# Hybrid pool / S5 / MoE decoder step: the samples' input rows move into the first block, the state-space tables load earlier, the scans go by halves of chunks

## The chip, the cores and the metric

The kernel runs on one core of one Trainium2 chip. The metric is the device time of one execution in microseconds, as the median of three runs. Engines are named as in the profile: PE (TensorE), PEld (its weight loads), DVE (VectorE), ACT (ScalarE), POOL (GpSimd), and SP, whose queue SPq issues most DMAs.

## What is computed

One layer of a decoder for 2048 prompt rows and 64 sample rows (8 sequences of 8 tokens), width 1024, all in float32. Only its first half matters here:

```python
mod = silu(c) @ w_ada + b_ada                      # shifts, scales, gates
h = modulate(rmsnorm(x, norm1_g), sh1, sc1)
u = h @ w_in                                       # 1024 columns
pool_out = pool_mixer(u[..., :512], ...)           # trailing means, per-group map
ssm_out  = ssm_mixer(u[..., 512:], ...)            # 32 groups of 16 channels, 64 complex states each
# ssm: h[t] = lambda * h[t-1] + B u[t];  y[t] = Re(C h[t]) + D u[t];  then gelu and a GLU
x = x + g1 * (concat(pool_out, ssm_out) @ w_out)   # then norm, MoE with top-2 of 16 experts, norm
```

## The kernel before

The kernel is a row of stages, each a block with a barrier at its end: `front`, `mixers`, `glu`, `out_projection`, `routing`, `experts`, `final_norm`. The change touches the first two. There is no scheduler: each engine runs its part of a stage in the order in which the code is written, and semaphores tie the engines together.

**`front`** first makes the modulation vectors: eight products of the conditioning with 1 MB slices of `w_ada` (L431), which arrive by DMA. Then it goes over the prompt in four blocks (b) of 512 rows. Each block has eight steps (m), one per 128 columns of `w_in`. A step is a product of 24 matmuls of 128x512 (each operand split into a high and a low part, `matmul3`, L112 to L114) into one of two banks of `psM`; then a part of the second half of `w_ada` (L443); and at some steps a transpose of a table chunk (L479, at m = 1 and 5), a pooling product (L503, at m = 2, 3, 4, 6), a kernel product (L491, at m = 4 and 7), and transposes for the next block (L453). ACT evacuates each product (`evac`). For m below 4 it goes to the pooling buffer, for the others to `ust`, from where SP stores it to `u_d` in DRAM with eight DMAs. A product may start when the evacuation two steps back is done. ACT's `pooled_out` of a pooling product is written behind the evacuation of the following step, and the next pooling product waits for it.

While this runs, DVE makes tables for the state-space part in eight chunks: WB, whose transposes are VB and go to `vb_d`; CL, to `cl_d`; and the convolution kernel inside a chunk of 8 tokens, `kk_d`. After the four blocks the 64 sample rows follow: their two products of 24 matmuls, a transposition, and 33 stores to DRAM.

**`mixers`** works on chunks of STEP = 8 tokens; the prompt has PCH = 256 chunks, with the 8 sample sequences NCH = 264. It loads U (all of `u_d`, 4.3 MB), VB, CL and the kernel T. The V products (L1043) give each chunk's input to the state, for 16 pairs of groups. DVE builds a table E of phases by doubling (L1130 to L1135). Then, in a loop of eight passes over two pairs each, DVE turns the inputs by E (L1160 to L1165), scans them over the 256 chunks (L1171) and turns them back (L1174 to L1179), and counts `h_ready` up by one. PE makes an output product Y for each of 32 groups: T times U (L1056) and CL times H, twice (L1058). ACT applies gelu and stores. The gate is

```python
for g in range(G):
    p, g2 = divmod(g, 2)
    pe.wait_ge(s["h_ready"], g // 4 + 1)
```

## Time and profile before

| what | us |
|---|---|
| median of three runs | 1396.2 |
| lowest, highest | 1390.39, 1398.18 |
| the profiled execution's own time | 1395.92 |
| its span, first to last instruction | 1394.1 |

All times below count from the start of the span. The time outside the span is 1.8 us. `front` lasts until 348.8, `mixers` until the first load of `glu` at 508.35. The names of the two stages stand ahead of the tiles in each row (`front_psM`, `mixers_H`).
### The profile page before, as it was taken

The numbers are of one execution on the slowest core, as the hardware profiler recorded it, in microseconds if no ns is written. First come the engines' busy times: TensorE is split into PE (matmuls) and PEld (weight loads), VectorE is DVE, ScalarE is ACT, GpSimd is POOL, SyncE is SP. The second block draws the span as 40 slices with busy tenths as digits, with TensorE's granted clock in tenths as the row PEclk, the third lists the DMA queues.
The fourth block names the chain that finished last, engine by engine and source line by source line (L and its number), as shares of the span: only waits on it lengthen the run. The fifth ranks groups of instructions, "written<-read, shape, count | busy, mean of one in ns | idle before, by whom it ended". The sixth has DMA issues, their size and how long they took to land. (4 is left out here: it accounts for less than half of the span.)

```text
span 1394.1 us, 18232 instructions
## 1 busy us (share of the span) xinstructions
PE 1145.1 (82%) x5387; PEld 861.2 (62%) x5388; DVE 754.9 (54%) x1246; ACT 476.8 (34%) x700; POOL 258.4 (19%) x322
## 2 busy tenths in 40 slices
PE   4789999993669948879999991399999999999910
PEld 0567676762335526658888881378778777787710
DVE  3844645530988714535444546746566656565326
ACT  2523333210411113313242322145465554544315
POOL 0251524420210000000000000113333233233200
PEclk9899999997655558889999995689999999999955
DMA  9725363432911157465434425368889987775459
GB/s 337 241 88 173 119 189 113 124 108 42 307 34 43 40 124 186 117 183 182 168 133 169 147 104 197 93 209 222 238 222 279 259 238 199 197 203 108 90 162 396
DMA packets 174281, 236.48 MB, mean 170 GB/s; under 512 B 71143, under 2 KB 130743, under 8 KB 172679
## 3 DMA queue, kind: packets, MB, share of 16 engines
q1 hardware_dynamic: 149833, 172.06, 38.3%
q0 software_dynamic: 13840, 50.60, 15.5%
q10 hardware_dynamic: 10566, 13.29, 2.9%
q8 instruction: 22, 0.36, 0.1%
q14 instruction: 20, 0.16, 0.0%
HBM read 164.00 MB, written 72.04 MB: 169 GB/s over the span
## 5 line engine op out<-in xcount | busy, mean ns | idle before, releaser
L112 PE MATMUL experts_psGU<-weights_we_hi,experts_x_hi 128*128 (+1 forms) x344 | 144.8, 421 | 8.5 <-DVE experts_x_lo L2044 6.7
L114 PE MATMUL experts_psGU<-weights_we_lo,experts_x_hi 128*128 (+1 forms) x344 | 137.8, 400 | 0.0
L113 PE MATMUL experts_psGU<-weights_we_hi,experts_x_lo 128*128 (+1 forms) x344 | 137.4, 399 | 0.0
L112 PE MATMUL out_projection_psO<-all_wo_hi,out_projection_m_hi 128*128 128x512 f32 x272 | 110.5, 406 | 9.7 <-DVE out_projection_m_lo L1477 9.7
L112 PE MATMUL front_psM<-front_hT_hi,front_w_hi 128*128 128x512 f32 x256 | 105.7, 413 | 3.4 <-DVE front_w_lo L819 3.4
L113 PE MATMUL out_projection_psO<-all_wo_hi,out_projection_m_lo 128*128 128x512 f32 x272 | 107.3, 394 | 0.0
L114 PE MATMUL out_projection_psO<-all_wo_lo,out_projection_m_hi 128*128 128x512 f32 x272 | 107.3, 394 | 0.0
L113 PE MATMUL front_psM<-front_hT_hi,front_w_lo 128*128 128x512 f32 x256 | 101.2, 395 | 0.0
L114 PE MATMUL front_psM<-front_hT_lo,front_w_hi 128*128 128x512 f32 x256 | 100.8, 394 | 0.0
L1940 POOL DMA_INDIRECT acc_d<-experts_o_sb,experts_to_col x43 | 71.0, 1650 | 153.1 <-issue 72.6
L112 PEld LDWEIGHTS experts_psGU<-weights_we_hi,experts_x_hi 128*128 128x128 f32 x344 | 65.7, 191 | 34.3 <-issue 22.3
L2044 DVE TENSOR_TENSOR experts_x_lo<-experts_psX,experts_x_hi 128x1024 fp32r<-128x1024 f32 x44 | 53.9, 1225 | 45.2 <-ACT experts_x_hi L1976 45.2
L114 PEld LDWEIGHTS experts_psGU<-weights_we_lo,experts_x_hi 128*128 128x128 f32 x344 | 65.5, 191 | 15.7
L112 PE MATMUL experts_psD<-weights_wd_hi,experts_hT_hi 128*128 x172 | 72.3, 420 | 1.9 <-DVE experts_hT_lo L2056 1.9
L113 PEld LDWEIGHTS experts_psGU<-weights_we_hi,experts_x_lo 128*128 128x128 f32 x344 | 65.9, 192 | 12.3
L2034 DVE TENSOR_TENSOR weights_we_lo<-weights_we_raw,weights_we_hi (+1 forms) x60 | 71.0, 1224 | 0.0
L113 PE MATMUL experts_psD<-weights_wd_hi,experts_hT_lo 128*128 x172 | 68.6, 399 | 0.0
L114 PE MATMUL experts_psD<-weights_wd_lo,experts_hT_hi 128*128 x172 | 68.4, 398 | 0.0
L1058 PE MATMUL mixers_psX<-mixers_H,mixers_CL 64*128 64x264 f32 x128 | 68.0, 685 | 0.0
L2063 DVE TENSOR_TENSOR experts_o_sb<-experts_psD,experts_g2r 128x1024 f32<-128x1024 f32 x43 | 52.7, 1225 | 27.1 <-PE experts_psD L114 27.1
L1976 ACT CAST experts_x_hi<-experts_psX 128x1024 fp32r<-128x1024 f32 x44 | 44.7, 1016 | 63.8 <-DMA experts_g<-mod_d 42.8
L2050 DVE SCALAR_TENSOR_TENSOR experts_hid<-experts_sg_e,all_gate,experts_psGU 128x256 f32<-128x256 f32 x43 | 20.6, 480 | 83.7 <-ACT experts_sg_e L1982 83.7
(403 smaller groups left out, 2341.4 us busy)
## 6 DMA issues: line engine op xcount, KB each, us to landing
front_raw<-in_w_ada SPq DMA_DIRECT2D x32, 512.0 KB, 4.0
weights_we_raw<-in_exp_w_gate SPq DMA_DIRECT2D x16, 1024.0 KB
weights_we_raw<-in_exp_w_up SPq DMA_DIRECT2D x16, 1024.0 KB
weights_wd_raw<-in_exp_w_down SPq DMA_DIRECT2D x16, 1024.0 KB, 13.1
front_raw<-in_w_ada SPq DMA_DIRECT2D x8, 1024.0 KB, 12.2
front_xraw<-in_x_prompt SPq DMA_DIRECT2D x4, 2048.0 KB, 9.7
out_projection_mixf<-mix_d SPq DMA_DIRECT2D x16, 512.0 KB
out_projection_xt<-in_x_prompt SPq DMA_DIRECT2D x16, 512.0 KB, 3.6
```

The source lines that it names most:

```text
L112: pe.matmul(out, l_hi, r_hi, start=start, stop=False)
L113: pe.matmul(out, l_lo, r_hi, start=False, stop=False)
L114: return pe.matmul(out, l_hi, r_lo, start=False, stop=stop)
L1058: mm = pe.matmul(x, CL[r, i, p, GH:], H[r, i, p, 0:NCH], start=False, stop=i == 1)
L1940: pool.indirect_dma_start(acc_d, bass.IndirectOffsetOnAxis(tc[:, u, :], 0), osb[:, u, :], None, compute_op=ALU.add).then_inc(added, 16)
L1976: act.copy(x_hi[:, u], psX[:].rearrange("p (k n) -> p k n", k=KD)).then_inc(xhi, 1)
L2034: dve.tensor_tensor(w_lo[:, u, q, :], wraw[:, u, q, :], w_hi[:, u, q, :].bitcast(F32), ALU.subtract).then_inc(wlo, 1)
L2044: dve.tensor_tensor(x_lo[:, u], psX[:].rearrange("p (k n) -> p k n", k=KD), x_hi[:, u].bitcast(F32), ALU.subtract).then_inc(xlo, 1)
L2050: dve.scalar_tensor_tensor(out=hid[:, u, :], in0=sg[:], scalar=R.gate[:, bass.ds(t, 1)], in1=psG[:, u, FH:2 * FH], op0=ALU.mult, op1=ALU.m ...
L2063: dve.tensor_tensor(osb[:, u, :], psD[:], g2r[:, u, :], ALU.mult).then_inc(oev, 1)
```

## The change

1. **Samples in the first block.** `x_smp` is loaded behind the first block's rows, normalised, transposed and modulated before the first product (`sample_split`). `sample_product(0)` stands ahead of the first product, `sample_product(1)` behind it, the transposition behind the second. Their 33 stores to DRAM are issued at b = 0, m = 2 (one) and m = 3 (32). The block for the samples at the end is gone.
2. **Loads begin in the last block.** U and VB lie where buffers of `front` become free before the last block. `fetch`, at b = 3, m = 0, loads the first 200 chunks of U and six eighths of VB; the last two VB chunks are written straight into VB; each step's part of the last block is read back by `last_load`. `mixers` loads neither any more.
3. **State-space inputs earlier.** C and B are loaded ahead of `w_ada`; B comes as 16 rows of 8 KB and is transposed by 32 PE transposes, in place of a load with 64-byte pieces.
4. **Scans by halves.** E covers 128 chunks (HC), not 256. The scans take four pairs (QP) at a time, 4 x 129 elements in one instruction; `rho` is zero in the first column of each pair's segment, so that the state carried in restarts each segment. The first half of the chunks is done for all four sets of pairs, then the second half. The Fori loop is written out.
5. **Kernel products tiled.** The four 16-column products of a chunk go to four 32-column parts of the array, without the semaphore between the halves.

```diff
+        U = k.over("U", [P, G, NCH], "junk")
+        VB = k.over("VB", [P, 2, PAIRS, P], "junk", skip=G * NCH * 4)
...
+                for i, n in enumerate(("ssm_c_re", "ssm_c_im")):
+                    sp.dma_start(crow[:, i, :].rearrange("h (g p) -> h g p", g=G),
+                                 a[n][0].rearrange("g h p -> h g p")).then_inc(s["c3_in"], 16)
+                for i, n in enumerate(("ssm_b_re", "ssm_b_im")):
+                    sp.dma_start(brow[:, i, :], a[n][0].rearrange("(k g) p h -> k (g p h)", g=2)).then_inc(s["b3_in"], 16)
...
+                def sample_store(m):
+                    sp.wait_ge(s["s_ev"], m + 1)
+                    if m == 0:
+                        sp.dma_start(u_pool[:, BUF:BUF + TS].rearrange("(m p) n -> p m n", p=P),
+                                     ust[:, 0, 0:QH * TS].rearrange("p (m n) -> p m n", m=QH)).then_inc(s["s_out"], 16)
...
+                        for q in range(QH):
+                            for i in range(STEP):
+                                c0 = q * TS + i * NSEQ
+                                sp.dma_start(u_v[i, q * GB:(q + 1) * GB, :, 0:NSEQ], ust[:, 1, c0:c0 + NSEQ]
+                                             ).then_inc(s["s_out"], 16)
...
+                def last_load(m):
+                    gs = slice((m - QH) * GB, (m - QH + 1) * GB)
+                    sp.wait_ge(ust_out[m % 2], 16 * STEP * (2 * (NBLK - 1) + (m - QH) // 2 + 1))
+                    sp.dma_start(U[:, gs, NCH - CB:NCH], u_d[:, gs, NCH - CB:NCH]).then_inc(s["u_last"], 16)
...
+                    c1 = NSEQ + (NBLK - 1) * CB
+                    sp.dma_start(U[:, :, 0:c1], u_d[:, :, 0:c1]).then_inc(s["u_last"], 16)
+                    sp.wait_ge(tst_out[1], 16 * VB_KEEP)
+                    sp.dma_start(VB[:, :, 0:VB_KEEP * CP, :], vb_d[:, :, 0:VB_KEEP * CP, :]).then_inc(s["vb_out"], 16)
...
+                        if b == 0 and m in (2, 3):
+                            sample_store(m - 2)
+                        if m == 0 and b + 1 == NBLK:
+                            fetch()
...
-                    for g2 in range(2):
-                        r = slice(NS * g2, NS * g2 + NS)
-                        if g2:
-                            pe.wait_ge(s["kk_half"], c + 1)
...
+                            for g2 in range(2):
+                                r, o0 = slice(NS * g2, NS * g2 + NS), CR * (2 * j + g2)
+                                mm = pe.matmul(x[o0:o0 + GH, 0:P], Bb[r, i, c * CP + j, :], CL[r, i, j, 0:P],
+                                               start=i == 0, stop=i == 1)
...
+                        if b == 0 and m == QH:
+                            act.wait_ge(s["s_out"], S_OUT)
...
-                    pe.wait_ge(s["h_ready"], g // 4 + 1)
+                    pe.wait_ge(s["h_ready"], PAIRS // QP + p // QP + 1)
...
-                for j in range(LOG_CH):
+                for j in range(LOG_CH - 1):
...
+                for half in range(2):
+                    c0 = NSEQ + 1 + half * HC
+                    for q in range(PAIRS // QP):
+                        ks = slice(q * QP, (q + 1) * QP)
...
+                        dve.tensor_copy(vt[:, :, :, 0], H[:, :, ks, c0 - 1])
```

The SP queue in the first block, before, from the adaLN loads (`front_raw`) of steps 0 to 3 to the eight stores of `ust` at m = 4:

```order
L291 DMA front_raw_69<-in_w_ada 128x1024 [waits fr_ada2_mm,fr_u_evac] x4
L310 DMA vb_d<-front_tst 256x1x256 [waits fr_x_evac]
L321 DMA cl_d<-front_CLst 256x1x288 [waits fr_cl_ready]
L343 DMA u_d<-front_ust 8x16x64 [waits fr_u_evac]
L343 DMA u_d<-front_ust 8x16x64 x7
L291 DMA front_raw_69<-in_w_ada 128x1024 [waits fr_ada2_mm]
L343 DMA u_d<-front_ust 8x16x64 [waits fr_u_evac]
```

After, from the adaLN load of step 3 on (`L362` is the store of the samples' rows):

```order
L315 DMA front_raw_74<-in_w_ada 128x1024 [waits fr_ada2_mm,fr_u_evac]
L362 DMA u_d<-front_ust 8x16x8 [waits fr_s_ev]
L362 DMA u_d<-front_ust 8x16x8 x31
L336 DMA vb_d<-front_tst 256x1x256 [waits fr_x_evac]
L346 DMA cl_d<-front_CLst 256x1x288 [waits fr_cl_ready]
L395 DMA u_d<-front_ust 8x16x64 [waits fr_u_evac]
L395 DMA u_d<-front_ust 8x16x64 x7
L315 DMA front_raw_74<-in_w_ada 128x1024 [waits fr_ada2_mm]
```

The 32 stores of the samples stand ahead of the table stores and of m = 4's own stores.

ACT at step m = 3 and 4 of the first block, before (`front_hf` is the modulation for the next block, `front_ust` the evacuation of m = 4, `front_pst` a pooling product's):

```order
L579 ACTIVATE front_hf<-front_psT,front_B_95,front_A_94 128x512 [waits fr_lo_done,fr_t_done] x2
L591 COPY front_ust<-front_psM 128x64x8 [waits fr_mm_done]
L607 ACTIVATE front_pst<-front_psC,front_pscale 128x512 [waits fr_p_out,fr_p_mm]
L609 DMA mix_d<-front_pst 128x512 [waits fr_p_evac]
```

After:

```order
L659 ACTIVATE front_hf<-front_psT,front_B_106,front_A_105 128x512 [waits fr_hs_lo,fr_lo_done,fr_t_done]
L659 ACTIVATE front_hf<-front_psT,front_B_106,front_A_105 128x512 [waits fr_lo_done,fr_t_done]
L673 COPY front_ust<-front_psM 128x64x8 [waits fr_s_out,fr_mm_done]
L689 ACTIVATE front_pst<-front_psC,front_pscale 128x512 [waits fr_p_out,fr_p_mm]
L691 DMA mix_d<-front_pst 128x512 [waits fr_p_evac]
```

The evacuation of m = 4 now waits for `fr_s_out`, which all 33 stores of the samples count up, and the pooling evacuation stands behind it.

The end of `front` on the SP queue, before:

```order
L310 DMA vb_d<-front_tst 256x1x256 [waits fr_x_evac]
L321 DMA cl_d<-front_CLst 256x1x288 [waits fr_cl_ready]
L364 DMA u_pool<-front_tail 128x4x15 [waits fr_tail_ok]
L305 DMA mod_d<-front_modA 9x256 [waits fr_a2_ev]
L305 DMA mod_d<-front_modA 9x256 x3
L316 DMA kk_d<-front_tst 16x512 [waits fr_kk_add]
L368 DMA u_pool<-front_ust 128x4x64 [waits fr_u_evac]
L374 DMA u_d<-front_ust 8x16x8 [waits fr_u_evac]
L374 DMA u_d<-front_ust 8x16x8 x31
L245 UNCONDITIONAL_BRANCH [waits fr_tst_out0,fr_mod_out1,fr_tst_out1,fr_mod_out0,fr_ust_out0,fr_cl_out,fr_ust_out1,fr_p_out,fr_tail_out]
```

After:

```order
L368 DMA front_U<-u_d 128x8x64 [waits fr_ust_out0]
L336 DMA front_VB<-front_tst 128x2x256 [waits fr_x_evac]
L346 DMA cl_d<-front_CLst 256x1x288 [waits fr_cl_ready]
L422 DMA u_pool<-front_tail 128x4x15 [waits fr_tail_ok]
L329 DMA mod_d<-front_modA 9x256 [waits fr_a2_ev]
L329 DMA mod_d<-front_modA 9x256 x3
L342 DMA kk_d<-front_tst 16x128 [waits fr_kk_add]
L342 DMA kk_d<-front_tst 16x128 x3
L368 DMA front_U<-u_d 128x8x64 [waits fr_mod_out1,fr_tst_out0,fr_mod_out0,fr_tst_out1,fr_cl_out,fr_ust_out1,fr_p_out,fr_tail_out]
L265 UNCONDITIONAL_BRANCH [waits fr_vb_out,fr_u_last]
```

The samples' 33 stores are gone from there. The last read of U waits for all table and modulation stores.

DVE in the scans, before, from the turned inputs to the scans of one pass (there are eight passes):

```order
L1163 TENSOR_TENSOR mixers_rt<-mixers_H,mixers_E 128x512
L65 ISA
L1164 TENSOR_TENSOR mixers_H<-mixers_rt 128x2x256 [waits m_dve_step]
L1165 TENSOR_TENSOR mixers_H<-mixers_rt 128x2x256
L65 REGISTER_ALU
L1171 ISA [waits m_dve_step]
L1171 SCALAR_TENSOR_TENSOR mixers_rt<-tables_sm,mixers_H 128x256
L65 REGISTER_ALU
L1171 SCALAR_TENSOR_TENSOR mixers_rt<-tables_sm,mixers_H 128x256 [waits m_dve_step]
L65 REGISTER_ALU
```

After, from the products with E to the products that turn back, of the first of eight sets:

```order
L1271 TENSOR_TENSOR mixers_rt<-mixers_H,mixers_E 128x512
L1272 TENSOR_TENSOR mixers_rt<-mixers_H,mixers_E 128x512
L1273 TENSOR_TENSOR mixers_rt<-mixers_H,mixers_E 128x512
L1274 COPY mixers_vt<-mixers_H 128x8 [waits m_dve_step]
L1275 TENSOR_TENSOR mixers_vt<-mixers_rt 128x4x128
L1276 TENSOR_TENSOR mixers_vt<-mixers_rt 128x4x128
L1278 SCALAR_TENSOR_TENSOR mixers_gt<-mixers_rho,mixers_vt 128x516 [waits m_dve_step]
L1278 SCALAR_TENSOR_TENSOR mixers_gt<-mixers_rho,mixers_vt 128x516
L1284 TENSOR_TENSOR mixers_rt<-mixers_gt,mixers_E 128x512 [waits m_dve_step]
L1285 TENSOR_TENSOR mixers_rt<-mixers_gt,mixers_E 128x512
```

A set has the same 12 operations of 512 elements, one small copy more, and two scans of 516 elements where four of 256 stood.

## Rows read from the trace of the kernel before

**Rows 1.** Windows by stage: start:end, length, engines' busy times, granted clock, DMA share, GB/s.

```profile
0.00:52.00 52.00, 27.01 (x143) 11.13 (x144) 25.34 (x85) 20.72 (x31) 1.15 (x9) 0.92 0.89 309
52.00:88.00 36.00, 30.72 (x136) 22.35 (x137) 26.06 (x75) 10.52 (x18) 17.29 (x20) 0.88 0.40 134
88.00:312.00 224.00, 216.70 (x1170) 156.16 (x1169) 109.05 (x303) 65.17 (x101) 86.66 (x88) 1.00 0.46 139
...
398.00:502.00 104.00, 103.65 (x194) 53.45 (x195) 74.53 (x121) 12.17 (x32) 0.00 (x0) 0.50 0.15 40
```

**Rows 2.** Timeline of TensorE at the start, start and duration in microseconds.

```profile
33.66 1.93 PE L431 MATMUL front_psA<-front_raw,front_cT 128*32 128x512 f32 x8 [2.63 <-DMA front_raw<-in_w_ada]
...
52.29 0.76 PE L112 MATMUL front_psM<-front_hT_hi,front_w_hi 128*128 128x512 f32 x1 [3.37 <-DVE front_w_lo L819]
...
60.23 0.64 PE L443 MATMUL front_psA<-front_raw,front_cT 128*32 128x256 f32 x8
...
66.47 0.64 PE L443 MATMUL front_psA<-front_raw,front_cT 128*32 128x256 f32 x8
```

**Rows 3.** Timeline of VectorE, the splitting of the first activations.

```profile
39.47 0.69 DVE L813 TENSOR_TENSOR front_hT_lo<-front_hf,front_hT_hi 128x512 fp32r<-128x512 f32 x1
```

**Rows 4.** Groups by form, TensorE: busy us, mean ns | idle before.

```profile
L112 PE MATMUL front_psM<-front_w_hi,front_hT_hi 128*64 128x512 f32 x16 | 6.3, 396 | 0.0
```

**Rows 5.** Timeline of TensorE, the first transpose of WB.

```profile
71.30 1.09 PE L479 MATMUL front_psX<-all_ident,front_WB 128*128 128x128 f32 x4 [4.20 <-DVEq L765]
```

**Rows 6.** Timeline of ScalarE in the first block, two evacuations.

```profile
85.95 0.59 ACT L587 COPY front_zu<-front_psM 128x512 f32<-128x512 f32 x1 [6.03 <-PE front_psM L114]
...
94.75 1.04 ACT L591 COPY front_ust<-front_psM 128x512 f32<-128x512 f32 x1 [4.46 <-PE front_psM L114]
```

**Rows 7.** Timeline of TensorE, a pooling product in the first block.

```profile
96.42 1.10 PE L503 MATMUL front_psC<-front_pooled,front_pw 128*128 128x512 f32 x2 [1.14 <-ACT front_pst L607]
```

**Rows 8.** Timeline of the SP queue from the end of the first stage to the mixers.

```profile
320.94 0.31 SPq L316 DMA_DIRECT2D kk_d<-front_tst  x1
327.62 19.52 SPq L374 DMA_DIRECT2D u_d<-front_ust  x32
348.84 0.36 SPq L956 DMA_DIRECT2D mixers_sprow<-in_state_pool  x1
```

**Rows 9.** Groups by form on TensorE: kernel products and V products.

```profile
L1043 PE MATMUL mixers_psX<-mixers_U,mixers_VB 128*64 128x264 f32 x128 | 17.4, 442 | 10.1 <-DMA mixers_VB<-vb_d 10.1
...
L491 PE MATMUL front_psX<-front_CLst,front_Bb 64*16 64x128 f32 x128 | 16.7, 270 | 0.5
```

**Rows 10.** A window of the mixers' load, columns as in rows 1.

```profile
365.00:383.00 18.00, 17.75 (x132) 10.64 (x132) 17.86 (x16) 13.96 (x64) 0.00 (x0) 0.83 1.07 323
```

**Rows 11.** Timeline of TensorE, an adaLN product in the last block.

```profile
277.50 0.64 PE L443 MATMUL front_psA<-front_raw,front_cT 128*32 128x256 f32 x8
```

**Rows 12.** Timeline of VectorE in the mixers, the table E and its end.

```profile
348.87 3.51 DVE L1137 COPY mixers_E<-tables_ph 128x16 f32<-128x16 f32 x1 [22.88 <-PEq L245]
...
364.40 1.22 DVE L1130 TENSOR_TENSOR mixers_rt<-mixers_E,tables_ph 128x1024 f32<-128x1024 f32 x1
...
386.04 0.56 DVE L1149 COPY mixers_H<-mixers_h 128x128 f32<-128x128 f32 x2
```

**Rows 13.** Timeline of VectorE in the mixers, second pass of the scan loop.

```profile
398.94 0.69 DVE L1160 TENSOR_TENSOR mixers_rt<-mixers_H,mixers_E 128x512 f32 x1 [0.91 <-DVE mixers_H L1179]
...
409.31 0.68 DVE L1179 TENSOR_TENSOR mixers_H<-mixers_rt 128x512 f32 x1
...
410.82 0.69 DVE L1160 TENSOR_TENSOR mixers_rt<-mixers_H,mixers_E 128x512 f32 x1 [0.82 <-DVE mixers_H L1179]
```

**Rows 14.** Groups by form on VectorE: the scans.

```profile
L1171 DVE TENSOR_TENSOR_SCAN mixers_rt<-tables_sm,mixers_H 128x256 f32 x32 | 22.1, 691 | 4.8 <-DVE mixers_rt L1171 2.1 <-DVE mixers_H L1165 0.3
```

**Rows 15.** Timeline of TensorE in the mixers, first and last output product.

```profile
398.35 1.22 PE L1056 MATMUL mixers_psX<-mixers_U,mixers_T 128*128 128x264 f32 x2 [8.67 <-DVEq L1180]
...
501.79 0.60 PE L1062 MATMUL mixers_psX<-all_ident,mixers_H 128*16 128x128 f32 x2
```

More of the change, by code:

```diff
@@ L451, in turn @@
                         pe.wait_ge(s["hf_done"], 8 * b + t - 1)
+                    if b == 1 and t == 0:
+                        pe.wait_ge(s["s_ev"], 2)
                     for j in range(tiles):
@@ L516, in _ @@
                 mm.then_inc(s["x_fill"], 1)
+                pe.wait_ge(s["c3_in"], 32)
+                x = fill(1)
+                for i in range(2):
+                    for p in range(PAIRS):
+                        c0 = (i * PAIRS + p) * GH
+                        mm = pe.transpose(x[:, c0:c0 + GH], crow[:, i, p * P:(p + 1) * P], idt[0:GH, 0:GH])
+                mm.then_inc(s["x_fill"], 1)
+                pe.wait_ge(s["b3_in"], 32)
+                x = fill(2)
+                for i in range(2):
+                    for h in range(GH):
+                        c0 = (i * GH + h) * PAIRS
+                        mm = pe.transpose(x[:, c0:c0 + PAIRS], brow[:, i, :].rearrange("k (q h) -> k h q", h=GH)[:, h],
+                                          idt[0:PAIRS, 0:PAIRS])
+                mm.then_inc(s["x_fill"], 1)
                 for t in range(2, NA):
@@ L520, in _ @@
                     turn(0, t, P, TPB)
+                pe.wait_ge(s["xs_norm"], 1)
+                for t in range(KD):
+                    mm = pe.transpose(psM[:, 0, t * TS:(t + 1) * TS], x_smp[:, t * P:(t + 1) * P], idt[0:TS, 0:TS])
+                mm.then_inc(s["xs_turn"], 1)
                 pe.wait_ge(s["mod_sb"], 1)
@@ L536, in _ @@
                         ada_second(8 * b + m)
+                        if b == 0 and m == 0:
+                            pe.wait_ge(s["w_l"], 8)
+                            pe.wait_ge(s["us_done"], 1)
+                            sample_product(1)
+                        if b == 0 and m == 1:
+                            sample_turn()
                         if m in VB_AT:
@@ L592, in evac, with table @@
                                  psM[:, m % 2, :].rearrange("p (c s) -> p c s", s=STEP)).then_inc(s["u_evac"], 1)
-                def table(f, rows):
+                def table(f, w, parts):
                     act.wait_ge(s["x_fill"], f + 1)
                     if f >= FILL0 + 2:
-                        act.wait_ge(tst_out[f % 2], 16 * ((f - FILL0) // 2))
-                    act.copy(tst[0:rows, f % 2, :], psX[0:rows, f % 2, :]).then_inc(s["x_evac"], 1)
+                        act.wait_ge(tst_out[f % 2], 16 * parts * ((f - FILL0) // 2))
+                    act.copy(tst[:, f % 2, 0:w], psX[:, f % 2, 0:w]).then_inc(s["x_evac"], 1)
                 def pooled_out(b, q):
@@ L614, in _ @@
                 act.copy(sm[:, 0:3, :].rearrange("p a k -> p (a k)"), psX[:, 0, 0:3 * PAIRS]).then_inc(s["x_evac"], 1)
+                act.wait_ge(s["x_fill"], 2)
+                act.copy(C[:].rearrange("p a k h -> p (a k h)"), psX[:, 1, :]).then_inc(s["x_evac"], 1)
+                act.wait_ge(s["x_fill"], 3)
+                for i in range(2):
+                    ins = act.copy(B[:, i].rearrange("p k h -> p h k"),
+                                   psX[:, 0, i * GH * PAIRS:(i + 1) * GH * PAIRS].rearrange("p (h k) -> p h k", h=GH))
+                ins.then_inc(s["x_evac"], 1)
                 act.wait_ge(s["arg"], 1)
@@ L635, in _ @@
                                 norm(b + 1, P, TPB)
[L636 to L637 removed]
                         if m - 1 in VB_AT:
[L639 removed]
+                            table(vb_fill(2 * b + VB_AT[m - 1]), BLK, 1)
                         if m - 1 in POOL_AT:
@@ L943, in mixers @@
         s = {n: k.sem("m_" + n) for n in names}
-        u_in = [k.sem(f"m_u_in{i}") for i in range(2)]
         y_out = [k.sem(f"m_y_out{i}") for i in range(2)]
@@ L964, in _ @@
                              allow_slow_non_contiguous=True).then_inc(s["pw_in"], 16)
-                for h in range(2):
-                    sp.dma_start(U[:, h * GH:(h + 1) * GH, :], u_d[:, h * GH:(h + 1) * GH, :]).then_inc(u_in[h], 16)
-                    ks = slice(h * PAIRS // 2, (h + 1) * PAIRS // 2)
-                    sp.dma_start(VB[:, :, ks, :], vb_d[:, :, ks, :]).then_inc(u_in[h], 16)
                 for i in range(2):
```

353 lines of the change are left out of this document (194 added, 159 removed).

## The prediction

> **What bounds the kernel now.** I read the windows by stage first [rows 1]. From 88 to 312, in the blocks of the first stage, PE is busy 216.7 of 224 us at full clock: PE's own program is the path. Ahead of that, the opening is loads (DMA share 0.89, 309 GB/s) and then a chain from the last adaLN product at 33.66 to the first input product at 52.29, which waits for DVE's `w_lo` [rows 2]. Behind the blocks, the SP queue alone works: 32 small stores take 19.52 us to issue, and the mixers begin at 348.84 [rows 8]. In the mixers DVE is the path until the first output product: table E until 386.04, then one pass of the scan loop, and PE starts at 398.35 after a wait for DVE [rows 12, 15]. From there PE is the path: 103.65 busy of 104 us, at a granted clock of 0.50 all the way [rows 1]. So the mixers' length is "time until the first Y" (49.5 us) plus 103.4 us (398.35 to 501.79) [rows 8, 15]. DVE's passes, 11.88 us each (398.94 to 410.82), already run ahead of PE, which takes 103.4 / 8 = 12.9 us for the four groups of a pass [rows 13]. A change to the scans is worth only what it does to the *first* Y.
>
> **The opening.** C, B (0.26 MB each) and the samples' rows (0.26 MB) now come ahead of the last adaLN slices: 0.79 MB at 309 GB/s is 2.5 us [rows 1]. C's pieces are 256 B and may go slower; I take 3, with 2 and 8 as ends. The early transposes of C and B fall where PE waits for slices anyway. The eight transposes of the samples come right ahead of those of the modulation: 1 us. `sample_split` stands between DVE's last split and `w_lo`: three operations of 0.69 [rows 3], a cast, two small copies and their waits, 3 us. Together **+7**.
>
> **The samples in block 0.** Their two products have weights of 64 columns, but the same 512 moving columns and the same 396 ns [rows 4], so each costs as much as any product: 60.23 to 66.47 less the 0.6 of the adaLN part is 5.6 [rows 2]. Two and the transposition: +11.7. The wait of 4.20 for WB at 71.30 is covered by them [rows 5], and about 1 us of slow clock after that wait goes too (52 to 88 has a mean clock of 0.88 [rows 1]). **+6.5**.
>
> **The new wait.** The 32 stores are now issued at step 3 of block 0, and ACT's evacuation of step 4 waits until all have landed. The trace has both prices: 19.52 us of issue, and at most 1.7 us from its end (347.14) to the next stage's first DMA [rows 8]. With 0.5 us for the adaLN load ahead of them, that evacuation starts 21.7 us after the one of step 3. Before it came 8.8 us after it (85.95 to 94.75) [rows 6]. Behind it on ACT stands the pooling evacuation, for which PE's next pooling product already waits 1.14 us [rows 7]; PE has nothing else to do, so the 12.9 us arrive on PE in full. After 14 us without work its clock should be low again, as at 52.29, where adaLN part and product took 60.23 - 52.29 = 7.9 us against 5.6: +2.3 [rows 2]. **+15**, between 0 (if the stores issue faster than before) and 18.
>
> **Kernel products.** 128 records take 16.7 us for 128 columns each: 1.02 ns a column [rows 9]. The only rows with two column parts of the array in turn are the V products: 17.4 us for 128 records of 264 columns at clock 0.83 [rows 9, 10], 0.43 ns a column at full clock. At that pace 9.6 us go; the ends are 0 (the parts don't overlap) and 14 (all four do). **-9**. Kernel stores go from one to four DMAs, 0.31 each [rows 8]; SP has room in the blocks. The samples' transposes in block 3: **-1**.
>
> **The fetch.** 4.9 MB at 323 GB/s [rows 10] are 15 us on the DMA engines from step 0 of block 3. Queued behind it on SP is the adaLN slice that PE wants at the fourth step (277.50 in the old trace [rows 11]), 20 us after that point; it just fits. **+1.5**, between 0 and 8. What this fetch and E's shorter table free in the mixers is not the load as such: V products were done before DVE was [rows 10, 12].
>
> **The end of the first stage.** Before: last kernel store at 320.94, mixers at 348.84 [rows 8]. Now the queue has four kernel stores (until 322.2), waits for them to land (1.7), reads the last part of U (0.5 and another 1.7), and ends: 326.7 in the old scale. **-22**. With 7 + 6.5 + 15 - 9 - 1 + 1.5 = +20 from above, the mixers start at 348.8 + 20 - 22 = 346.8.
>
> **Until the first Y.** E is built by doubling. Up to 32 wide it takes as long as before: 364.40 - 348.87 = 15.5 us. Its three pieces of 1024 elements took 21.6 (to 386.04) [rows 12]; one level of that size is left, in two halves, 7.7. `rho` is a copy of 2048 elements; 1024 take 1.2 and I take 2.3. With 0.5 for H's head the scans begin 26 us after the start (before: 37.7). A set costs what the pass cost without its loop, 398.94 to 409.99 = 11.05 [rows 13], less scans: a scan of 256 takes 691 ns [rows 14], one of 516 about 1.39 us, so two take 2.8 where four and their waits took 3.25; plus 0.15 for the copy: 10.7 (ends 9.8 and 11.5). Now the gate: a group waits for `4 + p // 4 + 1`, so the first Y needs set **five** of eight (the whole first half, then one set of the second), where it needed pass one. First Y: 26 + 5 x 10.7 + 0.3 = 79.8 us after the start, against 49.5: **+30**. Later sets come each 10.7, and PE takes 26 us for the eight groups of one: no further wait, and no gain.
>
> **Sum.** 20 - 22 + 30 = +28 on the span of 1394.1; with 1.8 outside it, 1395.9 + 28 = **1424 us**. The profiled execution (1395.92) and the median (1396.2) agree within 0.3. From `glu` on nothing changes.
>
> **Rivals.**
> *The output products run at full clock.* They would begin at 426.6 and take 51.7 instead of 103.4; the last set ends at 346.8 + 26 + 85.6 = 458.4, and eight groups after it take 12.9, so PE ends at 478.3, not 501.8: 1395.9 - 23.5 = 1372, faster. For it: the V products, the same data type, ran at a mean of 0.83 [rows 10]. Against: 104 us of these very products without a pause stayed at 0.50 [rows 1], they started after a wait then, and will again. It decides once about half of them run fast. Chance 0.06.
> The Trainium skill ("TensorE: Matmul & The Clock Gate", Part 1) says that sustained matmul activity releases the half-rate clock. By that rule the result would be the 1372 above; the row at 0.50 contradicts it for this stream, so I go by the row.
> *The stores of the samples don't stall PE*, because they issue faster in the middle of the stage: 1424 - 15 = 1409, still slower. Against it: the same 32 DMAs of the same shape, in one queue. Chance 0.12.
> *Loads collide.* The fetch holds SP or delays slices and stores, or C's small pieces hold the first adaLN slices: +6 to +14, 1430 to 1438. For it: the load share in the opening is already 0.89 [rows 1]. Chance 0.14.
> *The mixers' gain is larger than I see* (a set at 9.8, kernel products at their best): 1424 - 4.5 - 5 = 1414. Chance 0.10.
> *As forecast*, 1416 to 1431: 0.58.
>
> **The numbers.** 0.06 for faster lies below 1380. Errors of several terms in one direction could bring it to within 7 us of 1396: 0.07, and below that 0.02 more. About 0.5% (7 us) is what a measurement of this kernel can tell from no change; the three runs span 7.8. Faster 0.08, same 0.07, slower 0.85. The range goes from 1403, below the rival without the stall, to 1438.
>
> **What would show it.** Right: an ACT wait of 13 to 17 us on `u_d` stores near 108, with PE idle there; mixers from about 347; a PE wait of some 45 us for DVE ending near 426 with `h_ready` at five; 32 groups at 3.23 us and clock 0.50; an end near 530. Wrong: PE clock at 1.00 in the output products; a wait of DVE on the V products; kernel products still at 2.1 us for 16 records; first input product later than 62.

## The result, and the profile after

The changed kernel took **1425.0 us** (median of 4 runs, 1423.7 to 1426.4), the kernel before 1394.1 (4 runs, 1390.4 to 1398.2): a ratio of 1.022 with a 95% interval of 1.020 to 1.024. It is slower by 31 us; the forecast was 1424, slower by 28. The profiled execution took 1425.4 us with a span of 1423.6. Sizes that are read from traces compare one profiled execution with another, and stretches of the same program differ between executions: in three kernels whose first stage is the same, the change, e1 and e6 below, the mixers began at 352.5, 348.7 and 349.5. From the last output product to the end of the span, where no edit of this document reaches, the nine kernels with the output products as they were took 885.7 (e3) to 892.3 us (the kernel before).

The windows by stage of the changed kernel, columns as in [rows 1]:

```profile
0.00:58.00 58.00, 31.45 (x183) 16.55 (x184) 26.62 (x92) 23.84 (x37) 1.19 (x10) 0.86 0.91 321
58.00:110.00 52.00, 48.02 (x232) 32.92 (x232) 34.19 (x84) 12.81 (x23) 23.40 (x27) 0.93 0.22 66
110.00:322.00 212.00, 188.99 (x1055) 136.44 (x1055) 99.07 (x258) 57.75 (x92) 79.60 (x82) 0.95 0.52 159
...
352.00:430.00 78.00, 19.69 (x150) 12.63 (x151) 75.33 (x132) 18.10 (x73) 13.83 (x20) 0.63 0.28 61
430.00:534.00 104.00, 104.00 (x195) 53.77 (x196) 31.98 (x53) 12.48 (x32) 0.00 (x0) 0.50 0.15 41
```

PE is the path in the blocks as before, but idle for 23 of 212 us in the third window. Then comes the new long gap: in the 78 us from 352 to 430 DVE is busy 75.3 and PE 19.7. The last window is the one that [rows 1] ends with, the same 104 us at clock 0.50, only later.

TensorE's timeline, first the opening and block 0, then block 3, then the first output product; `[9.81 <-DVE ...]` is the idle time before and what ended it:

```profile
38.26 1.94 PE L483 MATMUL front_psA<-front_raw,front_cT 128*32 128x512 f32 x8 [1.37 <-DMA front_raw<-in_w_ada]
60.71 0.66 PE L117 MATMUL front_psC<-front_w_hi,front_hs_hi 128*64 128x512 f32 x1 [9.81 <-DVE front_w_lo L934]
85.69 0.64 PE L495 MATMUL front_psA<-front_raw,front_cT 128*32 128x256 f32 x8
124.10 2.05 PE L571 MATMUL front_psC<-front_pooled,front_pw 128*128 128x512 f32 x2 [14.58 <-ACT front_pst L689]
303.22 0.64 PE L495 MATMUL front_psA<-front_raw,front_cT 128*32 128x256 f32 x8 [2.61 <-DMA front_raw<-in_w_ada]
430.00 1.22 PE L1160 MATMUL mixers_psX<-front_U,mixers_T 128*128 128x264 f32 x2 [49.00 <-DVEq L1290]
```

The last adaLN slice is used 4.6 us later than in [rows 2], the first product comes 8.4 later, the adaLN part of step 1 19.2. The pooling product with the wait of 14.58 is that of [rows 7], 27.7 us later. The same wait seen from the queue and from ScalarE:

```profile
101.19 19.98 SPq L362 DMA_DIRECT2D u_d<-front_ust  x32
```

```profile
100.17 0.59 ACT L667 COPY front_zu<-front_psM 128x512 f32<-128x512 f32 x1 [6.03 <-PE front_psM L119]
...
122.46 1.02 ACT L673 COPY front_ust<-front_psM 128x512 f32<-128x512 f32 x1 [17.95 <-DMA u_d<-front_ust]
```

Between these two evacuations lie 22.3 us, where [rows 6] have 8.8. TensorE's row names ScalarE as what PE waited for; ScalarE's own row names the DMA, and only the queue's row shows that it is 32 stores. A wait is followed back until something was busy all along.

The end of the first stage in the SP queue, and the first scans on VectorE:

```profile
345.81 2.15 SPq L342 DMA_DIRECT2D kk_d<-front_tst  x4
349.20 0.38 SPq L368 DMA_DIRECT2D front_U<-u_d  x1
352.52 0.36 SPq L1066 DMA_DIRECT2D mixers_sprow<-in_state_pool  x1
```

```profile
375.93 1.39 DVE L1252 COPY mixers_rho<-tables_sm 128x2048 f32<-128x2048 f32 x1
...
377.97 0.71 DVE L1270 TENSOR_TENSOR mixers_rt<-mixers_H,mixers_E 128x512 f32<-128x512 f32 x1
...
382.24 2.36 DVE L1278 TENSOR_TENSOR_SCAN mixers_gt<-mixers_rho,mixers_vt 128x516 f32<-128x516 f32 x2
...
450.44 0.69 DVE L1270 TENSOR_TENSOR mixers_rt<-mixers_H,mixers_E 128x512 f32<-128x512 f32 x1
```

From 377.97 to 450.44 are seven units of the scan, 10.35 us each. Five of them end at 429.7, and PE starts at 430.00.

### The profile page after: what moved, and what is told of

It reads as the page before. It is cut to its first block and busy times, and to the rows that moved or that the text cites. A ratio compares the mean times of both kernels' runs of the same rounds, so it can differ in the third digit from the quotient of the medians.

```text
span 1423.6 us, 18154 instructions
## 1 busy us (share of the span) xinstructions
PE 1131.8 (79%) x5419; PEld 854.1 (60%) x5420; DVE 741.3 (52%) x1210; ACT 475.6 (33%) x703; POOL 257.7 (18%) x323
## 5 line engine op out<-in xcount | busy, mean ns | idle before, releaser
L1160 PE MATMUL mixers_psX<-front_U,mixers_T 128*128 128x264 f32 x64 | 39.9, 727 | 49.0 <-DVEq L1290 49.0
L2085 ACT CAST experts_x_hi<-experts_psX 128x1024 fp32r<-128x1024 f32 x44 | 44.7, 1016 | 64.1 <-DMA experts_g<-mod_d 43.1
```

Of the source, the lines that this page charges most:

```text
L1160: pe.matmul(x, T[:, g, :], U[:, g, :], start=True, stop=False)
L2085: act.copy(x_hi[:, u], psX[:].rearrange("p (k n) -> p k n", k=KD)).then_inc(xhi, 1)
```

## The experiments

Each table entry is a median against the median of the kernel before in the same series of runs. The last column is the ratio with its 95% interval. Two kernels of different series are compared by their differences to the kernel before.

| kernel | us | before | difference | ratio |
|---|---|---|---|---|
| the change | 1425.0 | 1394.1 | +30.9 | 1.022 [1.020, 1.024] |
| e1_set_order | 1393.5 | 1395.0 | -1.5 | 0.999 [0.998, 1.000] |
| e2_own_buffer | 1408.4 | 1395.0 | +13.4 | 1.010 [1.008, 1.013] |
| e3_kk_alone | 1380.0 | 1395.0 | -15.0 | 0.990 [0.987, 0.992] |
| e4_scans_alone | 1423.2 | 1395.0 | +28.2 | 1.020 [1.018, 1.023] |
| e5_order_and_buffer | 1376.4 | 1393.8 | -17.4 | 0.987 [0.984, 0.990] |
| e7_pairs | 1349.5 | 1393.8 | -44.3 | 0.968 [0.966, 0.970] |
| e8_split_fetch | 1372.6 | 1393.8 | -21.2 | 0.984 [0.982, 0.987] |
| e9_late_cb | 1370.5 | 1393.8 | -23.3 | 0.984 [0.982, 0.986] |
| e6_pairs | 1375.3 | 1394.6 | -19.4 | 0.986 [0.984, 0.988] |
| e10_everything | 1344.3 | 1394.6 | -50.4 | 0.964 [0.961, 0.966] |
| e11_pairs_on_before | 1378.7 | 1394.6 | -15.9 | 0.988 [0.986, 0.991] |
| e12_pairs_no_turn | 1350.2 | 1394.9 | -44.7 | 0.967 [0.965, 0.969] |

**The gate.** The theory: the loss is made by two waits, the first output product's for unit five (about 30 us) and block 0's for the samples' stores (about 15); the rest of the change gains. The main rival: the end of the mixers is set by the sum of DVE's or PE's work, and the order in it is free.

```
-                for half in range(2):
-                    for q in range(PAIRS // QP):
+                for q in range(PAIRS // QP):
+                    for half in range(2):
...
-                    pe.wait_ge(s["h_ready"], PAIRS // QP + p // QP + 1)
+                    pe.wait_ge(s["h_ready"], 2 * (p // QP) + 2)
```

> The changed kernel, but the scan units run set by set: both halves of set 0, then both of set 1, and so on; an output group waits for 2 * (p // QP) + 2 units instead of PAIRS // QP + p // QP + 1. Nothing is left out. Theory (the first output product sets the end, and it waits for unit five of eight): the scans start 25.4 us after the mixers do and a unit takes 10.3, so the first output product comes 25.4 + 2 x 10.3 + 0.1 = 46.1 us after the mixers' start instead of 77.5, and the 103.4 us of output products behind it stay as they are, since two units (20.6 us) feed eight groups (25.9 us): 1425.0 - 31.4 = 1393.6 us. Rival 1 (the end is set by all of DVE's work, not by its first part): the last unit ends at the same time as before, so the time stays at 1425. Rival 2 (the output products' pace depends on what runs beside them; an earlier start puts more DVE and store work beside them): they take 5 to 15 us longer, 1399 to 1409.

Measured 1393.5; against the kernel before that is 32.4 us less than the change. The first output product starts 46.5 us after the mixers do (77.5 in the change), and TensorE leaves the output products 103.4 us later:

```profile
395.21 1.22 PE L1160 MATMUL mixers_psX<-front_U,mixers_T 128*128 128x264 f32 x2 [17.35 <-DVEq L1290]
...
498.64 0.60 PE L1166 MATMUL mixers_psX<-all_ident,mixers_H 128*16 128x128 f32 x2
```

No scan was removed or made faster, only the order was changed. Both rivals fall. The change's scans alone, on the kernel before, are the other side of it (the loads of U and VB stay as they were; three of the edit's places):

```
-                    pe.wait_ge(s["h_ready"], g // 4 + 1)
+                    pe.wait_ge(s["h_ready"], PAIRS // QP + p // QP + 1)
...
-                for j in range(LOG_CH):
+                for j in range(LOG_CH - 1):
...
+                for half in range(2):
+                    c0 = NSEQ + 1 + half * HC
```

> The kernel before, with only the change's mixers' scans (table E half as long, scans by halves of the chunks over four segments, the gate at unit 5), and with its own loads of U and VB. Nothing is left out. Theory (the gate alone explains the loss, whatever the fetch does): scans start 25.4 us after the mixers' start, first output product at 25.4 + 5 x 10.3 + 0.1 = 77.0 instead of 49.5: 1394.1 + 27.5 = 1421.6 us. Rival 1 (in the changed kernel the scans were late or slow for something else in the front or the fetch): less than +20. Rival 2 (V products, done 34 us after the mixers' start here, hold the first units): above +30.

Measured +28.2 us. The first output product starts at 427.4, 77.7 after the mixers' 349.7. So the fetch in the first stage plays no part in this loss.

**The samples' stores.**

```
+        sst = k.over("sst", [P, QH * TS], "modA", skip=CW * 4)
...
-                        if b == 0 and m in (2, 3):
-                            sample_store(m - 2)
+                        if b == 0 and m == 2:
+                            sample_store(0)
+                        if (b, m) in ((0, 3), (1, 1), (1, 2), (1, 3)):
+                            sample_part(m if b else 0)
...
-                            act.wait_ge(s["s_out"], S_OUT)
+                            act.wait_ge(s["s_out0"], 16)
```

> The changed kernel, but the samples' rows of the state-space half lie in 1 KB of their own (over the second half of modA) instead of in ust, and their 32 small stores are issued eight at a time, at step 3 of block 0 and steps 1, 2 and 3 of block 1. The evacuation of step 4 then waits only for the one store of the pooling half. Nothing is left out. Theory (ACT's wait for the stores' landing reaches PE in full): evac(0,4) follows evac(0,3) by some 9 us instead of 22.3, and the 13.5 us plus about 1 of slow clock behind the pause go: 1425.0 - 14.5 = 1410.5 us. Rival 1 (it is SP's occupation that costs, wherever the stores stand): eight stores take 4.9 us of SP at each place, adaLN slices behind them come late, and half of the gain is lost: 1417. Rival 2 (the wait was hidden, and the pooling product was late for another reason): 1425.

Measured 17.5 us less against the kernel before than the change, the wait gone:

```profile
100.21 0.59 ACT L671 COPY front_zu<-front_psM 128x512 f32<-128x512 f32 x1 [6.03 <-PE front_psM L119]
...
109.01 1.04 ACT L677 COPY front_ust<-front_psM 128x512 f32<-128x512 f32 x1 [4.46 <-PE front_psM L119]
```

8.8 us apart again, as in [rows 6]. The mixers start at 336.0 instead of 352.5. Rival 1 falls: eight stores at a time cost nothing that can be seen. The edit does two things, the buffer of its own and the spreading of the stores; the wait needs the shared buffer, and the two weren't taken apart.

**The kernel products** alone, on the kernel before:

```
-                                mm = pe.matmul(x[0:GH, (2 * j + g2) * P:(2 * j + g2 + 1) * P], Bb[r, i, c * CP + j, :],
-                                               CL[r, i, j, 0:P], start=i == 0, stop=i == 1)
+                                r, o0 = slice(NS * g2, NS * g2 + NS), CR * (2 * j + g2)
+                                mm = pe.matmul(x[o0:o0 + GH, 0:P], Bb[r, i, c * CP + j, :], CL[r, i, j, 0:P],
+                                               start=i == 0, stop=i == 1)
```

> The kernel before, with only the tiled kernel products of the change (four column parts of 32, four stores of 16 partitions each, the skip term's table in the new layout). Nothing is left out. Theory: 128 records take 5.4 us as in the changed kernel instead of 16.7, all of it on PE's path in the first stage: 1394.1 - 11.3 = 1382.8 us. Rival 1 (they are hidden, or the wider copy and the four stores give it back): 1394. Rival 2 (as I forecast, two column parts in turn and no more): 1394.1 - 9 = 1385 or slower.

Measured -15.0 us (-12 to -18 by the interval). The group of this kernel by form:

```profile
L493 PE MATMUL front_psX<-front_CLst,front_Bb 64*16 64x128 f32 x128 | 5.0, 272 | 0.0
```

The mean of one record is 272 ns, where [rows 9] have 270. What changed is the busy time, 5.0 us where it was 16.7: the records run beside each other. The four of a group stand in four column parts, two of them on each half of the rows, and in e3's trace their starts lie within 20 ns, where before they were 109 ns apart. A mean duration alone would have shown no gain at all. From the first input product to the mixers' start this execution took 286.4 us, where the kernel before took 296.6: 10.2 of the 11.7 us arrive. At the mixers' start 9.2 are seen (339.6 against 348.8), as the first product came 0.9 later. Most of the rest of the 15.0 lies behind the last output product, 885.7 us here against 892.3, in stages that no edit touches and that differ as much between executions (above). So the trace gives this edit about 10 us, and the medians 12 to 18; why they give more isn't shown. Both rivals fall.

**Both repairs**, e1 and e2 in one kernel:

> The changed kernel with both repairs: scan units set by set, and the samples' rows of the state-space half in a buffer of their own with their stores spread. Nothing is left out. Theory (two separate causes on one path, the pause of the first stage and the late first output product): the gains add, 1425.0 - 31.5 - 16.6 = 1376.9 us, faster than the kernel before by 17. Rival (they overlap, so that a shorter first stage makes the mixers wait for loads): 1385 or more.

Measured 1376.4: the gains add (the forecast was 1376.9), and the change becomes faster than the kernel before, by 1.3%.

**The output products.** They are the longest part of the path that the change left alone, 103.4 us at clock 0.50. Each group runs T (all 128 rows), then H's products on 64 rows. The next edit takes the two groups of a pair together:

```
-                for g in range(G):
+                for p in range(PAIRS):
...
+                    for g2 in range(2):
+                        pe.matmul(xs[g2], T[:, 2 * p + g2, :], U[:, 2 * p + g2, :], start=True, stop=False)
+                    for i in range(2):
+                        for g2 in range(2):
+                            r = slice(NS * g2, NS * g2 + NS)
+                            mm = pe.matmul(xs[g2], CL[r, i, p, GH:], H[r, i, p, 0:NCH], start=False, stop=i == 1)
```

> As e5_order_and_buffer, and the output products of the two groups of a pair are issued in turn: T for both, then for re and for im the product on rows 0 to 63 for one group and on rows 64 to 127 for the other, into two banks. Nothing is left out. A group has six records in 3.235 us at the half clock. Theory (the records of the two row halves overlap, as those of the kernel products' column parts did): a pair takes 8 record times instead of 12, 4.3 us instead of 6.5, PE would need 69 us, and DVE's sets become the bound: the last is ready 25.4 + 82.4 = 107.8 us after the mixers' start, and four pairs behind it take 17.3, so 24.8 us less than e5_order_and_buffer. Rival 1 (row halves don't overlap): the same time as e5_order_and_buffer. Rival 2 (the denser stream raises the granted clock from 0.50): DVE bounds it even more, 30 us less or slightly more.

Measured 26.9 us less than e5 in the same series. TensorE's timeline at the first two sets of this kernel, and then its windows (busy time, granted clock, DMA share and GB/s) over the first pair of a set and over the rest of it:

```profile
381.39 2.10 PE L1165 MATMUL mixers_psX<-front_U,mixers_T 128*128 128x264 f32 x4 [18.18 <-DVEq L1298]
383.41 2.13 PE L1169 MATMUL mixers_psX<-mixers_H,mixers_CL 64*128 64x264 f32 x8
385.48 1.25 PE L1165 MATMUL mixers_psX<-front_U,mixers_T 128*128 128x264 f32 x4
386.66 1.16 PE L1169 MATMUL mixers_psX<-mixers_H,mixers_CL 64*128 64x264 f32 x8
...
402.04 2.13 PE L1165 MATMUL mixers_psX<-front_U,mixers_T 128*128 128x264 f32 x4 [9.32 <-DVEq L1298]
```

```profile
381.30:385.40 4.10, 4.01 (x12) 0.50 0.01 2
385.40:392.70 7.30, 6.80 (x38) 0.98 0.27 74
```

Two things happen. At the same clock of 0.50 the eight records of H take 2.1 us, as much as four took; so the halves of the rows overlap, and a pair takes 4.1 us instead of 6.5. And after the first pair the clock goes to the full 2.4 GHz, and a pair takes 2.2. In e5, whose groups are taken one by one, it never rises. TensorE's window of e5 (busy, clock, DMA share, GB/s):

```profile
381.00:482.00 101.00, 100.69 (x187) 0.50 0.15 41
```

So theory and rival 2 both hold in part, and DVE is the bound: PE waits 9.2 us for each set, and leaves the output products at 454.5, 119.8 us after the mixers' start (e5: 484.8, 150.1). Of these 30.3 us 26.8 are left at the first load of `glu`, since the stretch from the last output product to it takes 10.2 us and not 6.7. The Trainium skill ("TensorEngine Tiling (Array Packing)", Overview and Key Properties) says that products with at most 64 rows can run on two row tiles at once for up to twice the speed; the trace agrees, 2.1 us for eight records or for four.

To see what of the order is needed, e12 puts both products of the lower rows ahead of both of the upper rows (the lines against e7):

```
-                    for i in range(2):
-                        for g2 in range(2):
+                    for g2 in range(2):
+                        for i in range(2):
```

> As e7_pairs with one edit: the two groups of a pair still follow one another as T, T, then H's products, but both products on rows 0 to 63 come first and both on rows 64 to 127 behind them, no longer one on each half in turn. Nothing is left out. Theory (records overlap only where neighbours in the stream stand on different row halves, and only such a stream brings the granted clock above 0.50): one place per pair is left where the half changes, a pair takes close to the 6.47 us of the unpaired order at clock 0.50, and the time is that of e5_order_and_buffer, 1376 us, or some us less. Rival 1 (it is enough that the two groups stand in two banks and are taken together, whatever the order in a pair): the time of e7_pairs, 1349.5. Rival 2 (in between: overlap at one place raises the clock in part): 1355 to 1370.

Measured 1350.2, by the intervals the same as e7: my theory fell, and rival 1 stands. The group of H's products between 385.3 and 387.45 us, still at clock 0.50, in e12, and in e5 over a stretch as long (mean ns, and busy us ahead of it):

```profile
L1169 PE MATMUL mixers_psX<-mixers_H,mixers_CL 64*128 64x264 f32 x8 | 2.1, 681 | 0.0
```

```profile
L1168 PE MATMUL mixers_psX<-mixers_H,mixers_CL 64*128 64x264 f32 x4 | 2.1, 684 | 0.0
```

In e12's trace the eight records start two by two, 13 to 14 ns apart (at 385.40, 386.00, 386.44 and 386.88), and the two that report a finished group are the last two. So the upper rows' products, which are written behind both of the lower rows', run beside them: the overlap doesn't need neighbours on different halves. What the group-by-group order of e5 has, and e12 hasn't, is a product over all 128 rows between the one half's and the other's; that this is what prevents the overlap follows from the difference of the two orders, no run shows it by itself.

The same edit on the change as it was, with its late gate:

> The changed kernel with one edit: the output products of a pair's two groups are issued in turn (T for both, then the products on rows 0 to 63 and on rows 64 to 127 in turn), as in e7_pairs. The order of the scan units, and the gate at unit five, stay as in the change. Nothing is left out. In e7_pairs a pair took 2.25 us instead of 6.47, as the granted clock was high from the third pair on, and PE waited for DVE's sets. Theory (the gate at unit five costs something only because the output products are slow): the first output product stays at 77.5 us after the mixers' start, the eight groups of a set take 11 us, and the units come each 10.3, so PE ends at 77.5 + 4 x 11 = 121 after the mixers' start, as in e7_pairs (120.2), instead of 180.9: 1425.0 - 60 = 1365 us, and the order of the units is worth nothing then. Rival 1 (the late start costs its 31 us with fast products too): 1396. Rival 2 (the clock stays at 0.50 here, and only the row halves overlap, a pair in 4.3 us): PE takes 69 from the first product, 146.5 after the mixers' start: 1391.

Measured 50.3 us less than the change (against the kernel before), not 60. The first output product is at 427.2, 77.7 after the mixers' start, and PE leaves at 478.5, 129.0 after it and not 121. A third bound came up: with five of eight units ready at the start, PE waits for ScalarE's evacuations (11.5 us in 11 waits), and these wait for the stores from the two buffers `yst`. Two of the evacuations:

```profile
456.74 0.39 ACT L1184 ACTIVATE mixers_yst<-mixers_psX 128x264 f32<-128x264 f32 x1 [1.54 <-DMA g_d<-mixers_yst]
...
457.97 0.39 ACT L1184 ACTIVATE mixers_yst<-mixers_psX 128x264 f32<-128x264 f32 x1 [0.84 <-DMA g_d<-mixers_yst]
```

From the fifth pair on most pairs take 3.15 us, where a pair in e7 takes 2.2 at the full clock. Against e7, which has e1's order, PE leaves the output products 9.2 us later after the mixers' start (129.0 and 119.8); the medians, less e2's 17.5 us which this kernel lacks, give 44.3 - 19.4 - 17.5 = 7.4. So the order of the units is worth 7 to 9 us with the paired output products, and was worth 31 with the old order of these (77.5 and 46.5). The theory was right that the gate's price depends on what comes behind it, but not that it goes to nothing.

And on the kernel before:

> The kernel before with one edit: output products of a pair in turn, the gate p // 2 + 1 as it was for each pass of the scan loop. Nothing is left out. Theory (with fast products DVE's scans set the end, here with 8 passes of 11.9 us behind a longer table E): first output product 49.5 us after the mixers' start, seven more passes, then two pairs in some 6: 49.5 + 83.2 + 6 = 138.7 instead of 152.9: 1394.0 - 14 = 1380 us. The difference of 138.7 to the 120 of e7_pairs is then what the change's shorter E and scans are worth, which the slow products hide in both kernels. Rival 1 (only two pairs follow each pass, so that the clock never rises within one, and PE keeps some 8.6 us for each pass): the same end within 3 us, since DVE's pass is longer. Rival 2 (no overlap here): 1394.

Measured -15.9 us. PE leaves at 488.6, 139.6 after the mixers' start at 349.0. e7 needs 119.8, so the change's shorter table and scans, in e1's order, are worth 20 us once PE is no longer the bound. With slow output products the same scans in the same order were worth 3 us, by which the first output product came earlier (46.5 against 49.5), and in the change, behind its gate, they cost 28.

**The fetch, and C and B.** e8 moves only VB's part of the fetch to step 2; e9 moves the loads of C and B and their transposes:

```
+                def fetch_vb():
+                    sp.wait_ge(tst_out[1], 16 * VB_KEEP)
+                    sp.dma_start(VB[:, :, 0:VB_KEEP * CP, :], vb_d[:, :, 0:VB_KEEP * CP, :]).then_inc(s["vb_out"], 16)
...
+                        if m == 2 and b + 1 == NBLK:
+                            fetch_vb()
```

> As e5_order_and_buffer, but of the fetch in block 3 only U's load stays at step 0 and VB's comes at step 2. Nothing is left out. Theory (the fetch costs some 4 us, as SP stands 7.2 us at the issue of VB's load and 6.8 at the next two adaLN slices, and PE waits 2.5 us for a slice): 2 to 4 us less than e5_order_and_buffer. Rival (PE's lost time in block 3 isn't the fetch's): the same within 1 us.

Measured 3.9 us less than e5, with intervals that overlap, and the mixers start only 0.7 us earlier (334.0 against 334.7). But this execution was late from its opening on: its first input product came at 62.5, e5's at 58.9. The edit's own place shows the gain. Between the evacuations of steps 3 and 4 of block 3 lie 7.9 us, where e5 has 11.2, the change 11.5 and the kernel before 8.4; and PE's waits for adaLN slices from 105 us to 300 us sum to 0.3 us instead of 3.0. So VB's load cost some 3 us in block 3, and the later place takes them away. What stands behind U's load in e8, and VB's load at its new place:

```profile
269.27 9.90 SPq L330 DMA_DIRECT2D mod_d<-front_modA  x4
...
283.11 0.57 SPq L385 DMA_DIRECT2D front_VB<-vb_d  x1
```

> As e5_order_and_buffer, but C and B are loaded behind the first half of the input weights instead of ahead of the first adaLN slices, with their transposes ahead of the samples' product. Nothing is left out. Theory (the last adaLN slice is 4.6 us late in the changed kernel because of 0.5 MB of C and B and 0.26 MB of the samples' rows ahead of it; C's pieces of 256 B go slowly): the last slice comes 3 to 4 us earlier and the time is as much less. Rival 1 (the late slice comes from the samples' rows and the order of the other loads): less than 1 us. Rival 2 (C and B now come late for the first scan of tables on DVE): no gain, or a loss of 1 to 3.

Measured 6.0 us less than e5 (the intervals overlap a little), and the mixers start 5.6 us earlier. The last adaLN slice is used at 33.5 instead of 38.0, so the late slice was C's and B's; but the first product comes only 2.4 us earlier (56.5 against 58.9), since it waits for DVE's `w_lo`. By the evacuation of step 0 it is 3.7, because the records of the first product are down from 0.63 us to 0.40 after 3.0 us (at 59.5), and in e5 after 5.6 (at 64.5). Another 1.6 us come at step 4 of block 3, where e8's gain lies (9.6 us between the two evacuations, e5 11.2).

**Everything together:**

> All edits together: scan units set by set, the samples' own buffer with spread stores, pairs of output products in turn, VB's fetch at step 2 of block 3, C and B behind the first half of the input weights. Nothing is left out. Theory (the gains of the parts add, as they are at different places of one path): 1349.5 - 3.9 - 6.0 = 1339.6 us. Rival (with a shorter first stage, loads in the mixers come late, or the gains of the fetch and of C and B were scatter between runs): 1345 or more.

Measured 1344.3, 3.6% faster than the kernel before: against it 6.1 us less than e7, where the parts had promised 9.9. The mixers start at 328.0, 6.7 earlier than in e7. At the evacuation of step 3 of block 3 it is 3.7 us, e9's part, and at that of step 4 it is 7.0, with e8's 3.3. The sum of the medians counts 1.6 us of the gain at step 4 twice; the rest of its excess is within the intervals.

## Why the prediction was right

By its own steps, on the scale of the span:

- **The opening**, +7: measured +8.4. The last slice is 4.6 us late instead of 3, inside the bounds of 2 to 8; the rest (samples' transposes and `sample_split`) is 3.8 where I had 4.
- **The samples in block 0**, +6.5: up to step 3's evacuation 14.2 for this and the opening, forecast 13.5, so +5.8 for this.
- **The new wait**, +15: 13.5 in the trace up to the pooling product, 16.2 with the slow clock behind it (from the evacuation of step 3 to that of step 5 35.0 us, in e2 18.8; 14.7 and 14.9 in e1 and e6), and 17.5 by e2's median. The rival that the stores don't stall PE is out: 32 issues took 19.98 us, as in [rows 8].
- **Kernel products**, -9: the records take 5.4 us instead of 16.7, and e3's trace has -10.2 of it on the path. I priced them by V products, which use two column parts, and the four parts overlap further; the bound of 14 held it.
- **The fetch**, +1.5: +3.1 at step 4 of block 3 (11.5 us between two evacuations, before 8.4), inside 0 to 8; e8 took 3.3 away there. SP stood 7.2 us at the issue of VB's load and 6.8 at the two slices behind it, which my sum of 15 us on the DMA engines didn't contain.
- **The end of the first stage**, -22: from the start of the last stores to the mixers 16.3 us (336.2 to 352.5), where 36.3 had gone by before; -20. The four kernel stores took 2.15 us and not 4 x 0.31.
- **Until the first Y**, +30: 77.5 us instead of the forecast 79.8, so +28.0. The table and `rho` took 25.4 (forecast 26), a unit 10.35 (10.7). The two scans of a unit took 2.36 us and not 2.8. The gate at unit five was read right, and e1 and e4 show that it makes this term.
- **The output products**: 103.4 us at clock 0.50, as forecast. The rival of the full clock did not come about, and the late start did nothing for it.

At the mixers' start the forecast was -2 (346.8) and the trace has +3.7 (352.5). The sizes above, with -1 for the samples' transposes as forecast, sum to +2.3, so 1.4 us stay unassigned. Opening, wait, fetch and end all cost more, or gave less, than forecast, by one to two us each; that the first stage came out 5.7 us worse was offset from two sides. The first output product came 2.0 us less late than forecast, so that PE leaves the output products at +31.7, where the forecast says +28; and of these 29.5 are left at the end of the span, since the unchanged stages behind took 890.2 us where they had taken 892.3, which is less than executions differ by. Mechanism and place of each large term were right. That the total came out within 1 us of 1425.0 is luck in part: it needed errors of opposite sign and a scatter of 2 us.

## What to carry to other kernels

Where a consumer is slower than its producer, what counts is the first piece that it can start with: order the producer's units so that one consumer's worth is complete first, whatever that does to the loop's looks. A buffer that is reused across a burst of small stores costs the burst's whole issue time (0.6 us each here) at the next writer; 1 KB that lies idle elsewhere, with the stores spread, took all of it away. And a change that makes a hidden engine faster shows little until the bound beside it moves: in the right order the scans here were worth 3 us, then 20.

## What the runs showed of the hardware

- The granted clock of a busy TensorE doesn't always rise. 101 us with 100.7 us busy stayed at 0.50 (1.2 GHz) with groups taken one by one; with pairs (e7) the clock was at 0.98 behind a first pair of 4.1 us that was no busier, and was at 0.50 again behind each wait of 9 us for DVE. The Trainium skill ("TensorE: Matmul & The Clock Gate", Part 1) says that activity releases the throttle; in the first of these streams the trace disagrees, in the second it agrees. Which property of the stream decides it wasn't tested; the two differ in how many records run beside each other, and in the order of the products.
- Products on rows 0 to 63 and on rows 64 to 127 overlapped fully (eight records in 2.1 us, four in 2.1) even where all of one half stood in the program ahead of the other's: in e12 the later half's started 13 ns behind the earlier half's. Column parts of 32 overlapped too (e3, with two parts on each half of the rows): 128 records in 5.0 us instead of 16.7, with the mean duration at 272 ns where it was 270.
- Behind the load of U (3.3 MB) the SP queue's next issue was held: that of VB's load (1.6 MB) took 7.2 us in the change, and the two adaLN slices (0.5 MB each) behind it 6.8. In e8 four stores of 9 KB stood behind U's load and took 9.9 us, and VB's load, at its later place, 0.57. A small store takes 0.6 elsewhere.
